# Where sixteen conditioning slabs of layer 2 are computed: in the first FFN, or inside the first mixer

### What is the reference?

```python
mod = c_act @ w_ada[li] + b_ada[li]
sh1, sc1, g1, sh2, sc2, g2 = jnp.split(mod[:, None, :], 6, axis=-1)
mod_c = cc_act @ w_ada[li] + b_ada[li]
m = unpack(modulate(rms_norm(x, norm1_w[li]), sh1, sc1) @ w_in[li], lb_all[li])
```

### Which lines change?

Slabs 0 to 7 and 12 to 19 of layer 1 leave `FILL["w_up", 0]`, where the four slabs of layer 0 stay. They become the list `AMID`, one per attention step `st` = 0 to 15 of layer 0's mixer. Each is loaded into one fixed place, the slot where `w_out` item (0,1) lay; that item is now loaded after the last of the sixteen. PE spreads slab `st-1`, waits for the load of slab `st` and multiplies it, ahead of the transposes in the step's second half. ACT copies at the end of its step, DVE adds the bias after its combination. SP loads slab `m` once PE has finished slab `m-1`. The result rows get one buffer of their own.

```diff
+        amid_row = sb("conditioning_row", 256)[:, :]
...
+        amid_in = sem("amid_conditioning_weights_in")
...
-                ("w_up", 0): ([(0, n) for n in range(20, 24)] + [(1, n) for n in (*range(8), *range(12, 20))], [1] * 20),
+                ("w_up", 0): ([(0, n) for n in range(20, 24)], [1] * 4),
...
+        AMID = [(1, n) for n in (*range(8), *range(12, 20))]
+
+        def amid_home():
+
+            return slot(item["w_out", 0, 0, 0] + 1)
...
+            if (li, n) in AMID:
+                return amid_row
...
 (PE, attention(li), between the two halves of a step's work)
                     yield
+                    if li == 0 and 0 <= st - 1 < len(AMID):
+                        ada_spread(*AMID[st - 1])
+                    if li == 0 and st < len(AMID):
+                        pe.wait_ge(amid_in, 16 * (st + 1))
+                        quadrants(("ada", *AMID[st]), amid_home())
                     if 0 <= st - 1 < U:
...
 (SP, in the loop over the plan)
+                if key == ("w_out", 0, 0, 1):
+                    for m, lj in enumerate(AMID):
+                        if m:
+                            sp.wait_ge(full, full_after(("ada", *AMID[m - 1])))
+                        src_ = A["w_ada"][lj[0], :, 256 * lj[1]:256 * lj[1] + 256].rearrange("(k p) n -> p k n", p=P)
+                        sp.dma_start(amid_home().rearrange("p (k n) -> p k n", k=KT), src_).then_inc(amid_in, 16)
+                    sp.wait_ge(full, full_after(("ada", *AMID[-1])))
...
 (ACT, end of an attention step)
+                    if li == 0 and st < len(AMID):
+                        ada(*AMID[st])
                     yield
...
 (DVE, combine(li), end of a step)
+                    if li == 0 and 0 <= st - 1 < len(AMID):
+                        ada(*AMID[st - 1])
                     yield
```

### What did one profiled run look like?

The page is one execution under the profiler, slowest core; times in us unless marked ns, Lnnn a source line. Parts: engine busy times, 40 slices in busy tenths (PEclk is TensorE's granted clock), DMA queues, the critical chain, the costliest instruction groups (busy, mean ns, idle before and its releaser), DMA issues.

```text
span 1905.6 us, 27835 instructions
## 1 busy us (share of the span) xinstructions
PE 1801.6 (95%) x11520; PEld 1509.8 (79%) x11520; DVE 1038.9 (55%) x1456; ACT 847.7 (44%) x1226; POOL 97.2 (5%) x177
## 2 busy tenths in 40 slices
PE   5999988799999999999988998998999999999998
PEld 3787766677777778878766798977999979889876
DVE  1343376555454463554556666666556665455475
ACT  2332555434333342344364454544343455565563
POOL 0000011210000000010011100001000010000010
PEclk9999999899999999999999999999999999999999
DMA  9553100034554532233410356543666565545562
GB/s 304 203 185 133 67 1 2 23 111 133 176 168 150 169 133 78 100 116 111 140 60 23 116 183 198 173 161 122 177 185 191 158 188 174 170 164 171 176 112 62
DMA packets 211596, 260.49 MB, mean 137 GB/s; under 512 B 4674, under 2 KB 173300, under 8 KB 211344
## 3 DMA queue, kind: packets, MB, share of 16 engines
q1 hardware_dynamic: 207850, 247.43, 40.1%
q0 software_dynamic: 3232, 11.15, 2.8%
q10 hardware_dynamic: 389, 0.15, 0.0%
HBM read 257.58 MB, written 1.12 MB: 136 GB/s over the span
## 4 chain that ended last, share of the span: by engine, by line
PE 70%; DVE 11%; ACT 7%; DMA 6%; issue 3%; SPq 2%; POOL 1%; DVEq 0%; ACTq 0%; POOLq 0%
PE acc L734 20%; PE acc L736 20%; PE acc L735 20%; DVE weights_low L1926 2%; ACT weights_high L1477 2%; PE acc L776 2%; DMA weights<-in_w_in_dram 2%; DVE scratch L2105 2%; DMA weights<-in_w_up_dram 2%; DMA weights<-in_attn_w_in_dram 1%; SPq L1301 1%; DMA weights<-in_w_down_dram 1%; PE acc L991 1%; POOL small L1351 1%; ACT scratch L1903 1%
## 5 line engine op out<-in xcount | busy, mean ns | idle before, releaser
L1926 DVE TENSOR_TENSOR weights_low<-weights,weights_high 128x2048 fp32r<-128x2048 f32 (+1 forms) x184 | 417.1, 2269 | 556.5 <-ACT weights_high L1477 556.3
L1477 ACT ACTIVATE weights_high<-weights 128x2048 fp32r<-128x2048 f32 (+1 forms) x184 | 348.3, 1895 | 629.3 <-DMA weights<-in_w_up_dram 196.1
L734 PE MATMUL acc<-normed_t_high,weights_high 128*128 128x256 f32 (+1 forms) x1824 | 578.3, 317 | 15.5 <-DVE weights_low L1926 14.6
L736 PE MATMUL acc<-normed_t_high,weights_low 128*128 128x256 f32 (+1 forms) x1824 | 565.4, 310 | 0.0
L735 PE MATMUL acc<-normed_t_low,weights_high 128*128 128x256 f32 (+1 forms) x1824 | 564.6, 310 | 0.0
L734 PEld LDWEIGHTS acc<-normed_t_high,weights_high 128*128 128x128 f32 x1824 | 347.1, 190 | 44.3 <-DVE weights_low L1926 18.4
L735 PEld LDWEIGHTS acc<-normed_t_low,weights_high 128*128 128x128 f32 x1824 | 345.0, 189 | 24.2 <-issue 4.1
L736 PEld LDWEIGHTS acc<-normed_t_high,weights_low 128*128 128x128 f32 x1824 | 344.6, 189 | 20.9
L734 PE MATMUL acc<-weights_high,normed_t_high 128*128 128x512 f32 (+1 forms) x792 | 310.0, 391 | 8.8 <-DVE normed_t_low L2249 6.7
L736 PE MATMUL acc<-weights_high,normed_t_low 128*128 128x512 f32 (+1 forms) x792 | 306.0, 386 | 0.0
L735 PE MATMUL acc<-weights_low,normed_t_high 128*128 128x512 f32 (+1 forms) x792 | 306.0, 386 | 0.0
(11 more groups left out here) (251 smaller groups left out, 1791.1 us busy)
## 6 DMA issues: line engine op xcount, KB each, us to landing
weights<-in_w_up_dram SPq DMA_DIRECT2D x44, 1024.0 KB, 6.6
weights<-in_attn_w_in_dram SPq DMA_DIRECT2D x40, 1024.0 KB, 5.1
weights<-in_w_ada_dram SPq DMA_DIRECT2D x38, 1024.0 KB, 5.3
weights<-in_conv_w_in_dram SPq DMA_DIRECT2D x32, 1024.0 KB, 5.7
weights<-in_w_in_dram SPq DMA_DIRECT2D x24, 1024.0 KB, 7.3
weights<-in_w_down_dram SPq DMA_DIRECT2D x20, 1024.0 KB, 5.1
arena<-in_w_ada_dram SPq DMA_DIRECT2D x8, 1024.0 KB, 9.5
weights<-in_w_out_dram SPq DMA_DIRECT2D x8, 1024.0 KB, 5.1
```

Of the source, the lines that this page charges most:

```text
L734: pe.matmul(o, ah, bh, start=start, stop=False)
L736: return pe.matmul(o, al, bh, start=False, stop=stop)
L1477: act.activation(hi_slot(n)[:, 0:used], slot(n)[:, 0:used], ACT.Copy).then_inc(hi_in.sem, 1)
L1926: dve.tensor_tensor(slot(n, ring_lo)[:, 0:used], slot(n)[:, 0:used], hi_slot(n)[:, 0:used], ALU.subtract).then_inc(lo_in.sem, 1)
```

### How fast was the old version?

| | us |
|---|---|
| median of three runs | 1911.04 |
| profiled execution, its time | 1907.58 |
| profiled execution, its span | 1905.6 |
| first mixer, about | 219 to 358 of the span |
| w_up stage of layer 0, about | 436 to 705 of the span |

### Faster or slower?

Change in run time: +0.36%.

The changed kernel takes 1916.49 us, the median of 20 runs (1904.43 to 1930.56), against 1909.91 us for the kernel before in 20 runs (1903.65 to 1912.52). The ratio is 1.0036, 95% interval 1.0023 to 1.0049: slower by 0.36%, about 7 us. A second occasion gave 1.0027 (1.0011 to 1.0043). The range held it (1902 to 1924); the forecast case, no difference that can be told, did not come; the side taken by the slower rivals did.

A forecast was written before the change was run, and what follows sets the result against it. PE, busy 95% of the span, was taken to bound the kernel. -26.4 (w_up stage) + 25.6 (mixer instructions) - 5.9 (hidden) + 7.7 (new waits) = +1.0 us, so 1912.0 us in the runs; range 1902 to 1924.

The forecast's parts named there:

- the forecast case: Whole kernel: 1912.0 us in the runs, a difference under 0.2% that can't be told from none; chance 0.36.
- the slower rivals: Mixer: clock falls in the new DMA waits, 1918.6 us or more, chance 0.23; nothing hides, 1918 us, chance 0.13.
- The w_up stage's term: w_up stage: sixteen items at 1.65 us each leave PE's path, giving back 26.4 us (25.6 to 26.6).
- Instructions less what hides: Mixer: sixteen products and spreads at 1.6 us each, 25.6 us, less 5.9 us hidden in PE's existing waits.
- Point (1): Mixer, step 0: the product stands just ahead of L1008's 1.4 us wait, so 1.0 us hides.
- point (4): Mixer: waits on ACT's exponential (3.9 and 2.1 us) don't hide; the new groups open banks first and inherit them.
- Point (2): Mixer: three waits of L1075 on DVE's combination, 3.6 us, come behind the new work; 2.0 us counted as hidden.
- Point (3): Mixer's end: the 0.9 us wait of L1008 hides behind slab 15.
- Point (5): Mixer: of L959's ten waits (4.7 us), about 0.4 us hides in each of five units, 2.0 us.
- The new waits: Mixer: one home for sixteen loads, 5.5 us from product to product, stalls PE 7.7 us in units 0 to 4.
- Forecast: one such long fall again, somewhere: Mixer clock: one long stretch at 1.2 GHz, like that begun at 281 and costing some 6.6 us, recurs.
- The first rival: Unit 4 and units 0 and 1: clock falls in the new DMA waits, 6.6 us per extra fall, 1918.6; chance 0.23.

The follow-up runs named there:

- one_load: Changed kernel with slab 0 loaded once and used sixteen times, the other fifteen loads and PE's waits for them left out: 1898.43 us; again, 1904.34 us.
- no_slabs: Changed kernel with the sixteen slabs computed nowhere, their values set to zero once: 1887.06 us, ratio 0.9872 to the kernel before.
- before_busy: Kernel before with 3 useless matmuls at each of eight first steps, no slab moved: 1907.20 us, ratio 0.9994.
- eight_first: Changed kernel with only slabs 0 to 7 in the mixer, at first steps of pairs; 12 to 19 stay in the w_up stage: 1894.40 us.
- twelve: Changed kernel with twelve slabs in the mixer, at the eight first steps and steps 10, 12, 14, 16: 1893.46 us; again, 1895.01 us.
- two_homes: Changed kernel, loads alternating between two slots, first output slab loaded and split at the mixer's end: 1909.87 us; with fourteen loads left out, 1909.69 us.
- fill_waits: Changed kernel with 17 useless matmuls in PE's waits for the load at steps 1, 3, 5, 9, 12 and 14: 1911.62 us, ratio 1.0007.
- eight_second: Changed kernel with only slabs 0 to 7 in the mixer, at second steps of pairs (1, 3, 5, 7, 9, 12, 14, 16): 1902.35 us, ratio 0.9965.

### Why was the prediction right or wrong?

**The w_up stage's term** was 26.4 us. The profiles give about 28 (1.70 us per item instead of 1.65, which is 27.2, and the rest from the other slabs), the run without slabs 26.4 at equal clock. Right.

**Instructions less what hides** was 25.6 - 5.9 = 19.7 us. The one-load kernel less no_slabs gives 18.9 and, by its second run, 20.7 at equal clock. Right in sum, but not in each part. Point (1) was wrong: step 0's product opens a bank too and waits 1.0 us on ACT itself, so most of the 1.4 us of L1008 was inherited like the waits of point (4), which holds. Point (2) gave 3.6 us for 2.0, all of the waits on DVE's combination. Point (3) gave 0.1 (0.9 to 0.8), for 0.9. Point (5) gave 1.9 (4.7 to 2.8), for 2.0. With some small new waits on the conditioning row, PE's waits other than for loads fell from 17.2 to 13.0 us, 4 us where 5.9 were counted; so the instructions must have cost somewhat less than 1.6 us per slab as well.

**The new waits** were 7.7 us at steps 1, 3, 5, 7, 9. Measured 8.8 in the profile, 9 in the runs. The sizes at steps 1 (2.6 for 1.8) and 12 and 14 (1.2 for 0) were too low, step 7 had none in one profile and 1.1 us in the other. The loop is 5.4 us, for 5.5. The sentence that DVE and ACT can't run ahead held: without the waits the kernel gained about what they had lasted.

**The sum**, +1.0, is +1.5 to +2.1 at equal clock. (Its upper end, +14, left out the 3 us of the other steps.) What failed is the step "Forecast: one such long fall again, somewhere". The changed kernel runs at 0.979 to 0.981, the one before at 0.9836: 0.003 to 0.004, at 1.3 us per 0.001 some 4 to 5 us, and these make the difference from "can't be told" to slower. That the range held the time all the same is the work of its clock cases: the likeliest case alone, 1908 to 1915, does not. The first rival had the side and the place, unit 4 and units 0 and 1 (falls at 243, 264 and 322, and at the same waits in the second profile). Its price, 6.6 us for each fall beyond the first, is of the size that the runs lose on average, but the profiles have three such falls, one of them short. Its mechanism is shown in part: the three long waits ended in a fall each time, and filled waits bring the mean clock from 0.979 to 0.984 and remove these falls in the profile, though a long one came elsewhere and the added work may be what raised the mean. It is not the whole: without any wait for a load the clock was 0.986 and 0.983 with one home, and 0.981 and 0.982 with two.

**By the Trainium skill's rule** (TensorE: Matmul & The Clock Gate, "HAM oscillation — how this bites in real kernels") the prediction counted a fall at every DMA wait, 1920 us. That is more than the section says: the kernel that it describes waits about 3 to 5 us for each DMA. Here falls came at waits of 2.0 to 2.9 us, shorter than those, and in these two profiles none at the waits for a load of 1.1 us and less. At 1916.5 the measurement lies between that count and the forecast.

**What stays open.** Which property of the kernel sets its clock, and so where the 4 to 5 us of the clock come from. With work at first steps alone, or nearly, it is higher (before_busy 0.989, eight_first 0.988, twelve 0.991 and 0.989); every kernel with a product at the second steps of units 0 to 3 is at 0.979 to 0.986 (changed, one_load, two_homes, fill_waits, eight_second). The kernels with no such work at either step lie in that same range (before 0.982 to 0.985, no_slabs 0.982), so second steps need not be harmful. That is an association over the kernels run, with no experiment that varies those steps alone at twelve slabs. The profiles of changed, two_homes and eight_second show falls at different units, so a single profile does not settle it. Nor is the mean clock the mixer's alone: more than half of the time at half rate lies outside it (about 37 of 64 us in the changed kernel's profile, 47 of 85 in its second, 36 of 53 in the kernel before), and part of each difference may come from there.

### What carries over to other kernels?

Moving work from a full stage into one with waits pays only as far as it hides: here eight of sixteen slabs gave all that the move could give at equal clock, and one buffer with a 5.4 us round trip between products only 4 to 5 us apart gave it back in waits. Space the uses of a single buffer by more than the round trip, or move fewer. When run times scatter by more than the effect, put each run's clock beside its time before reading a difference into the instructions.

### What was not expected of the hardware?

PE work that computes nothing, by estimate 11 us of it (24 matmuls of 0.47), left the kernel's time unchanged (ratio 0.9994) because the mean clock rose from 0.984 to 0.989, and it narrowed the runs to 1905.6 to 1910.1. The same eight products one step later changed the mean clock by 0.006. And the same program ran between 0.971 and 0.988 from one execution to the next.
